# Eight experts' results per token: the scatter back to tokens in plain fp32 instead of two reduced parts

## The chip, the cores and the metric

The kernel runs on one core of a Trainium2 chip. The metric is device time in microseconds for one launch; lower is better. The kernel before was timed in three runs.

## The reference, cut to what matters

The model is two blocks of two layers each, over 256 tokens of width 1024, all in fp32. Every layer ends in a mixture of 16 experts, so there are four such stages. Two of them (numbers 0 and 1, from the first block) have experts of width 256 and multiply the sum by a gain vector; two (numbers 2 and 3) have experts of width 512 and no gain:

```python
# stages 0 and 1                                # stages 2 and 3
hg = einsum('td,edf->tef', t, w_gate)           for e in range(16):
hu = einsum('td,edf->tef', t, w_up)                 hdn = silu(t @ w_gate[e]) * (t @ w_up[e])
act = silu(hg) * hu * combine[..., None]            y = y + combine[:, e:e+1] * (hdn @ w_down[e])
y = einsum('tef,efd->td', act, w_down)
x = layer_norm(ALPHA * x + g2 * y, g, b)        h = layer_norm(ALPHA * h + y, g, b)
```

Each token has a weight in `combine` for two of the 16 experts and zero for the others. All four sums over experts feed a residual addition and a layer norm.

## The kernel before, in words

The experts' weights stream from HBM in slots of 2 MB, issued by SyncE one after another (L1629) into a ring of SBUF buffers; a slot is issued when TensorE has used the last one in the same buffer. A stage is a loop over 8 pairs of experts (`PAIRS`). A pair takes three slots in stages 0 and 1 (`fc` = 2, "narrow") and six in stages 2 and 3 (`fc` = 4, "wide"). Slots are issued in the order of use, and past the end of a stage into the next one.

For each expert up to 64 of its tokens (`CAP`) are gathered by a matmul with a 0/1 matrix (`gather`, L801, tokens in a high and a low reduced part, fp32r). TensorE then runs, per pair `p`: `up(p)` (L847, gate and up products of both experts, each a 64-column half of the array, fp32), the gather for a later pair (only for p < 6), the first half of `scatter(p - 1)` (L881), `flip_act(p)` (L872, transposes of the activations that VectorE has made at L2581), the second half of `scatter(p - 1)`, for even `p` the transposes of `spread_places` (L856), and `down(p)` (L899, fp32, again 64 columns per expert), which leaves 128 rows (64 of each expert) by 1024 columns in two PSUM banks. After the last pair comes `scatter(7)` alone.

`scatter` brings a pair's 128 rows back to 256 tokens: the 0/1 matrix `BACK` (128 rows by 256 tokens for each pair, copied from PSUM to `mt_sb` by VectorE, L2574) is the stationary operand, the pair's results are the moving one, and the sums over the pairs stay in four PSUM banks `acc[2 * n + t]`, `n` the half of the 1024 columns and `t` the half of the tokens. fp32r is a reduced fp32, so the results go in two parts:

```python
for n in ns:                                                     # L877
    pe.wait_ge(y_lo_ready, 2 * (before_pairs + p) + n + 1)
    for t in range(TT):
        for part in (Y_HI, Y_LO):
            ins = pe.matmul(acc[2*n+t], BACK[:, p, t*P:(t+1)*P], part[:, n, :], ...)   # L881
```

The parts are made after `down`, for each of the two halves `n`: in the narrow stages VectorE multiplies the bank in place by the gain (L2597); ScalarE copies the bank to `Y_HI` (L1799 for n = 0, L1804 for n = 1), which rounds it; VectorE subtracts (L2601) and leaves the rest in `Y_LO`. `half_summed` releases the half n = 0 while `down` still works on the half n = 1.

The order of all engines is written out by hand, with semaphores; there is no planner. After the last pair each engine has a branch that is not entered (`all_tokens`), then VectorE reads the `acc` banks in the residual addition (`residual_norm`, L2267, for t = 0 both halves with their statistics at L2214 and L2220, then t = 1), and ScalarE loads the table for the square root (L1675) and computes it (L1712).

Of the kernel before, what the change touches and what calls it, by code (L numbers as in the profile page):

```python
# [11 lines left out]
ALU = mybir.AluOpType  # L12
# [4 lines left out]
P = 128  # L17
# [151 lines left out]
def pair_slots(fc):  # L169

    return fc + fc // 2
# [84 lines left out]
def build(nc, x, consts, vecs, cols, rows, ln_vecs, stream, rel_rows, out):  # L256
    with ExitStack() as ctx:
# [8 lines left out]
        def sem(name):  # L266
            return ctx.enter_context(nc.semaphore(name))

        ring = [sb(f"ring{i}", SLOT) for i in range(RING)]
        x_sb, ln_sb = (sb(n, 2 * D) for n in ("x_sb", "ln_sb"))  # L270
        (xn_sb, xn_r), (ht_sb, ht_r), (mt_sb, mt_r) = (sb_twin(n, 2 * D) for n in ("xn_sb", "ht_sb", "mt_sb"))
        cst, cst_r = sb_twin("cst", N_CONST + 2 * D)
        vec, col = sb("vec", N_VECS - N_EARLY_VECS), sb("col", N_COLS - N_EARLY_COLS)
        gain_sb = cst[:, N_CONST:N_CONST + 2 * D]
# [74 lines left out]
        def cut(o, a, b):  # L349
# [18 lines left out]

        SEL = ht_r[:, :].rearrange("p (t n) -> p t n", t=TT)
        SEL_F = ht_r[:, :].bitcast(F32).rearrange("p (t n) -> p t n", t=TT)  # L370
        BACK = mt_r[:, :].rearrange("p (a t) -> p a t", a=PAIRS)
        X_HI = area_r[:, 0:2048].rearrange("p (t n) -> p t n", t=TT)
        X_LO = xn_r[:, :].rearrange("p (t n) -> p t n", t=TT)
        XG = [cut(2048 + 2048 * i, KD, 4 * CAP) for i in range(2)]
        SILU, ACTS, ACTT = area[:, 6144:6656], area[:, 6656:7168], area[:, 7168:7680]
        Y_HI, Y_LO = (area_r[:, 7680 + D * i:7680 + D * (i + 1)].rearrange("p (a n) -> p a n", a=2) for i in range(2))

        PARTS = area[:, 2048:2048 + T]
        COMB = cut(2048, NE, T)
# [55 lines left out]
            sem(n) for n in ("parts_summed", "parts_by_act", "logits_summed", "logits_made", "scores_made"))  # L435
        rows_split, tokens_scaled = sem("rows_split"), sem("tokens_scaled")
        counted, counts_read = sem("counted"), sem("counts_read")
        exp_ready, y_scaled = sem("exp_ready"), sem("y_scaled")
        chosen_ready, overflow_ready = sem("chosen_ready"), sem("overflow_ready")

        x_hi_ready, x_lo_ready = (sem(n) for n in ("x_hi_ready", "x_lo_ready"))
# [3 lines left out]
            sem(n) for n in ("comb_summed", "comb_slot_ready", "place_spread", "back_ready"))  # L445
        silu_ready, act_ready, act_flipped, act_t_ready = (
            sem(n) for n in ("silu_ready", "act_ready", "act_flipped", "act_t_ready"))
        half_summed, y_hi_ready, y_lo_ready = (
            sem(n) for n in ("half_summed", "y_hi_ready", "y_lo_ready"))

        def overflow_sems(name):

# [166 lines left out]
        def _(pe):  # L619
# [150 lines left out]
            def moe(number, fc):  # L770
# [104 lines left out]
                def scatter(p, ns=range(2)):  # L875

                    for n in ns:  # L877
                        pe.wait_ge(y_lo_ready, 2 * (before_pairs + p) + n + 1)
                        for t in range(TT):
                            for part in (Y_HI, Y_LO):  # L880
                                ins = pe.matmul(acc[2 * n + t][:, :], BACK[:, p, t * P:(t + 1) * P], part[:, n, :],  # L881
                                                start=p == 0 and part is Y_HI, stop=p == PAIRS - 1 and part is Y_LO)
                            if p == PAIRS - 1:
                                ins.then_inc(acc_filled, 1)

# [33 lines left out]
                def all_tokens():  # L919

                    steps = 2 * fc
                    pe.wait_ge(y_lo_ready, 2 * (before_pairs + PAIRS))
                    for t in range(TT):
                        pe.wait_ge(rest["rest_ready"], t + 1)
                        for half in range(2):
                            for k in range(4):
                                c = (4 * half + k) * P
                                ins = pe.transpose(work[2 + half][:, k * P:(k + 1) * P], XN[:, t, c:c + P], ident)
                        ins.then_inc(rest["steps_done"], 1)
                        pe.wait_ge(rest["comb_spread"], t + 1)  # L930
                    pe.wait_ge(rest["rest_ready"], TT + 1)
                    over_comb = route[:, 8 * 32:9 * 32].rearrange("p (t n) -> p t n", t=TT)
                    for b in range(PAIRS):
                        if b >= 2:
                            pe.wait_ge(rest["comb_spread"], TT + b - 1)
                        for i in range(2):
                            for t in range(TT):
                                ins = pe.matmul(work[b % 2][:, i * T + t * P:i * T + (t + 1) * P],
                                                over_comb[:, t, 2 * b + i:2 * b + i + 1].to_broadcast([P, P]), ident,
                                                start=True, stop=True)  # L940
                        ins.then_inc(rest["steps_done"], 1)
                    pe.wait_ge(rest["comb_spread"], TT + PAIRS)
                    with pe.Fori(0, PAIRS * steps) as i:
                        pe.wait_ge(rest["loaded"], i * (16 * (2 * fc + 1)) + 16 * (2 * fc + 1))
                        for half, w in enumerate((ALL_GATE, ALL_UP)):
                            for k in range(KD):
                                ins = pe.matmul(work[0][:, half * T:(half + 1) * T], w[:, k, :], HT[:, k, :],
                                                start=k == 0, stop=k == KD - 1)
                        ins.then_inc(rest["summed"], 1)
                        pe.wait_ge(rest["act"], i + 1)  # L950
                        for b in range(4):
                            n, t = b // 2, b % 2
                            ins = pe.matmul(acc[b][:, :], ALL_ACT[:, t * P:(t + 1) * P], ALL_DOWN[:, n * W:(n + 1) * W],
                                            start=False, stop=False)
                        ins.then_inc(rest["steps_done"], 1)

                for p in range(PAIRS):
                    up(p)
                    if p == 0:
                        wait_gathered(0)  # L960
                    if p < PAIRS - 2:
                        if p == 0:
                            banks = [work[3], work[2]]
                            pe.wait_ge(comb_slot_ready, 2 * number + 1)
                        else:
                            banks = [work[1], work[2]] if p % 2 else [work[2], work[3]]
                            pe.wait_ge(y_lo_ready, 2 * (before_pairs + p))
                        for h in range(2):
                            gather(p // 2 + 1, p % 2 * 2 + h, banks[h])
                    if p == 4:  # L970
                        pe.wait_ge(overflow_ready, C.seen(overflow_ready))
                        over = pe.value_load(overflow[0:1, 0:1], min_val=0, max_val=1)
                    if p == 1:
                        wait_acc_free()
                    if p:
                        scatter(p - 1, range(1))
                    flip_act(p)
                    if p:
                        scatter(p - 1, range(1, 2))
                    down(p)  # L980
# [660 lines left out]
        def _(act):  # L1641
# [120 lines left out]
            def moe(number, fc, func, scale, shift):  # L1762
# [21 lines left out]
                def pair(p):  # L1784
# [6 lines left out]
                        take_gathered(p // 2 + 1, p % 2 * 2, bank, 4 + 2 * p)  # L1791
                    act.wait_ge(act_flipped, before_pairs + p + 1)
                    act.activation(ACTT[:, 0:fc * P], work[0][:, 0:fc * P], ACT.Copy).then_inc(act_t_ready, 1)
                    banks = [work[3], work[2]] if p % 2 else [work[1], work[2]]
                    if number < DEPTH:
                        act.wait_ge(y_scaled, 2 * (before_pairs + p) + 1)
                    else:
                        act.wait_ge(half_summed, before_pairs + p + 1)
                    act.activation(Y_HI[:, 0, :], banks[0][:, :], ACT.Copy).then_inc(y_hi_ready, 1)  # L1799
                    if number < DEPTH:  # L1800
                        act.wait_ge(y_scaled, 2 * (before_pairs + p) + 2)
                    else:
                        act.wait_ge(*slot_free(s0 + (p + 1) * per_pair - 1))
                    act.activation(Y_HI[:, 1, :], banks[1][:, :], ACT.Copy).then_inc(y_hi_ready, 1)  # L1804

                def all_tokens():

# [386 lines left out]
        def _(dve):  # L2194
# [323 lines left out]
            def experts(number, fc, scale, shift, before_combine, combine_now, between=()):  # L2518
# [58 lines left out]
                def pair(p):  # L2577
# [10 lines left out]
                    if p == 1:  # L2588
                        slot_combs(2, PAIRS, work[1])
                    banks = [work[3], work[2]] if p % 2 else [work[1], work[2]]  # L2590
                    for n in range(2):
                        if number < DEPTH:
                            if n == 0:
                                dve.wait_ge(half_summed, before_pairs + p + 1)
                            else:
                                dve.wait_ge(*slot_free(SLOTS[MOE_NAMES[number]] + (p + 1) * pair_slots(fc) - 1))
                            dve.tensor_tensor(banks[n][:, :], banks[n][:, :], GAIN[:, 1, n * W:(n + 1) * W], ALU.mult)\  # L2597
                               .then_inc(y_scaled, 1)
                            dve.wait_ge(y_scaled, 2 * (before_pairs + p) + n + 1)
                        dve.wait_ge(y_hi_ready, 2 * (before_pairs + p) + n + 1)  # L2600
                        dve.tensor_tensor(Y_LO[:, n, :], banks[n][:, :], Y_HI[:, n, :], ALU.subtract).then_inc(y_lo_ready, 1)  # L2601

                def all_tokens():

# [636 lines left out]
```

## Time and profile before

| | |
|---|---|
| median of 3 runs (lowest to highest) | 1542.32 us (1539.61 to 1542.69) |
| the profiled execution, its own time | 1542.35 us |
| its span, first to last instruction | 1540.5 us |
| PE, PEld, DVE, ACT, POOL busy | 93%, 53%, 35%, 22%, 10% |
| mean DMA rate, HBM to SBUF | 299 GB/s |
| mean granted TensorE clock | 0.966 |

The profile comes from one execution. PE is TensorE's matmul side, PEld its loads of stationary operands, DVE is VectorE, ACT is ScalarE, SPq is SyncE's DMA queue. The granted clock is a share of full speed. Matmuls are pipelined and the end of each record is modelled, so the distance from start to start tells what one costs, and not its duration. An fp32 matmul of 512 columns stands in the trace as two records, an fp32r one as one.

### The profile page before, as it was taken

Reading aid. Unit: us, or ns where it says so; the run is one execution under the profiler, and the core shown is the slowest. Engines: PE = TensorE matmul, PEld = TensorE weight load, DVE = VectorE, ACT = ScalarE, POOL = GpSimd, SP = SyncE. Lnnn points to the kernel's source line nnn. Section 1 sums busy time; section 2 is a strip of 40 time slices with the busy share of each in tenths; the row PEclk is TensorE's granted clock in tenths of the full one; section 3 lists DMA queues with packets and bytes.
Section 4 is the critical chain, followed back from the end, with each engine's and each line's share of the span. In section 5 each row is a group of like instructions: output and inputs, shape, how many; then the busy total and the mean of one; then the engine's idle time right before and its main releaser. Section 6 shows DMA issues by size and latency. Waiting matters only on the chain.

```text
span 1540.5 us, 16133 instructions
## 1 busy us (share of the span) xinstructions
PE 1433.6 (93%) x6724; PEld 820.7 (53%) x6724; DVE 542.8 (35%) x1077; ACT 335.5 (22%) x732; POOL 147.8 (10%) x103
## 2 busy tenths in 40 slices
PE   6999999799899999879989998999988998999995
PEld 3686884354378788435436444434435764444432
DVE  2591245523565124542251133121014353312113
ACT  3103231321211323132123132101102342211111
POOL 1008820000002920000000000000000000000000
PEclk8999999899899999989989998999998999999998
DMA  9996352999667641399946558799999407799995
GB/s 377 412 383 253 132 205 113 372 399 428 245 240 287 265 157 63 135 385 394 426 178 241 207 219 327 322 427 428 427 428 408 166 0 326 288 430 427 428 428 239
DMA packets 36875, 462.55 MB, mean 300 GB/s; under 512 B 4120, under 2 KB 6440, under 8 KB 8216
## 3 DMA queue, kind: packets, MB, share of 16 engines
q1 hardware_dynamic: 34112, 448.91, 71.2%
q0 software_dynamic: 1648, 10.39, 1.7%
q10 hardware_dynamic: 1032, 2.10, 0.7%
q8 instruction: 57, 0.93, 0.2%
q14 instruction: 26, 0.21, 0.0%
HBM read 458.24 MB, written 3.15 MB: 299 GB/s over the span
## 4 chain that ended last, share of the span: by engine, by line
PE 86%; DVE 5%; DMA 5%; ACT 2%; issue 1%; SPq 0%; DVEq 0%; ACTq 0%
PE work L847 19%; PE work L654 13%; PE work L899 10%; PE work L637 8%; PE acc L654 7%; PE acc L637 5%; DMA ring<-in_stream 5%; PE work L801 5%; PE acc L881 3%; PE work L646 3%; PE work L1357 2%; PE acc L1502 2%; PE work L1148 1%; PE acc L1170 1%; DVE stat L2214 1%
## 5 line engine op out<-in xcount | busy, mean ns | idle before, releaser
L847 PE MATMUL work<-ring,area 128*64 128x512 f32 x864 | 196.5, 599 | 3.2 <-DMA ring<-in_stream 3.2
L847 PEld LDWEIGHTS work<-ring,area 128*64 128x64 f32 x864 | 63.5, 138 | 122.8 <-issue 117.8
L654 PE MATMUL work<-ht_sb,ring 128*128 128x256 f32 x576 | 126.3, 380 | 0.6 <-ACT ht_sb L1683 0.6
L654 PEld LDWEIGHTS work<-ht_sb,ring 128*128 128x128 f32 x576 | 109.0, 190 | 17.7 <-issue 2.3
L654 PE MATMUL acc<-ht_sb,ring 128*128 128x256 f32 x512 | 114.0, 381 | 0.0
L2581 DVE SCALAR_TENSOR_TENSOR area<-area,comb_slot,work 128x256 f32<-128x256 f32 (+1 forms) x32 | 19.7, 614 | 262.2 <-ACT area L1788 262.2
L654 PEld LDWEIGHTS acc<-ht_sb,ring 128*128 128x128 f32 x512 | 96.1, 190 | 14.8 <-issue 2.0
L637 PE MATMUL work<-ring,ht_sb 128*128 128x512 f32 (+1 forms) x224 | 95.3, 586 | 4.2 <-ACT ht_sb L1683 2.6
L847 PE MATMUL work<-area 128*64 128x512 f32 x400 | 90.7, 594 | 2.3 <-DMA area<-in_stream 2.3
L2601 DVE TENSOR_TENSOR area_r<-work,area_r 128x512 fp32r<-128x512 f32 x64 | 44.3, 692 | 137.7 <-ACT area_r L1799 109.7
L899 PE MATMUL work<-ring,area 128*64 128x512 f32 x384 | 87.5, 597 | 0.0
L1659 ACT ACTIVATE area<-work 128x512 f32<-128x512 f32 (+1 forms) x53 | 30.6, 591 | 235.3 <-PE work L654 117.4
L1788 ACT ACTIVATE area<-work 128x256 f32<-128x256 f32 (+1 forms) x32 | 15.7, 492 | 298.9 <-PE work L847 298.9
L505 POOL DMA_DIRECT2D ln_sb<-in_ln_vecs x8 | 4.5, 557 | 781.9 <-DMA early<-in_stream 444.5
L881 PE MATMUL acc<-area_r,mt_sb_r 128*128 128x512 f32 x256 | 73.5, 410 | 3.3 <-DVE area_r L2601 3.3
L637 PE MATMUL acc<-ring,mt_sb 128*128 128x512 f32 x160 | 71.4, 595 | 2.6 <-DVE mt_sb L2842 2.6
L637 PEld LDWEIGHTS work<-ring,ht_sb 128*128 128x128 f32 x224 | 45.8, 208 | 50.1 <-issue 44.3
L801 PE MATMUL work<-ht_sb_r,area_r 128*128 128x256 f32 x256 | 58.4, 312 | 4.5 <-DVE ht_sb_r L2531 4.5
L801 PEld LDWEIGHTS work<-ht_sb_r,area_r 128*128 128x128 f32 x256 | 42.5, 205 | 30.9 <-issue 28.5
L847 PEld LDWEIGHTS work<-area 128*64 128x64 f32 x400 | 28.8, 137 | 56.4 <-issue 51.7
L899 PE MATMUL work<-area 128*64 128x512 f32 x256 | 58.1, 595 | 0.0
L801 PE MATMUL work<-ht_sb_r,xn_sb_r 128*128 128x256 f32 x256 | 54.5, 297 | 0.0
(360 smaller groups left out, 1911.0 us busy)
## 6 DMA issues: line engine op xcount, KB each, us to landing
ring<-in_stream SPq DMA_DIRECT2D x136, 2048.0 KB, 13.0
area<-in_stream SPq DMA_DIRECT2D x46, 2048.0 KB, 12.0
cst<-in_stream SPq DMA_DIRECT2D x14, 2048.0 KB, 15.3
early<-in_stream SPq DMA_DIRECT2D x14, 2048.0 KB, 21.2
ln_sb<-in_ln_vecs POOLq DMA_DIRECT2D x8, 1024.0 KB, 11.6
rel_rows<-mt_sb ACTq DMA_DIRECT2D x1, 2048.0 KB
area<-in_stream SPq DMA_DIRECT2D x2, 1024.0 KB, 10.4
mt_sb<-in_stream SPq DMA_DIRECT2D x2, 1024.0 KB, 16.3
```

The costliest lines, as they stand in the source:

```text
L637: ins = pe.matmul(dst, src[:, k, t * P:(t + 1) * P], w[:, k, c0:c0 + n], start=k == 0, stop=k == KD - 1)
L646: ins = pe.matmul(dst, tokens[:, k, r, :], w[:, k, c0:c0 + n], start=k == 0, stop=k == KD - 1)
L654: ins = pe.matmul(dst, w[:, k, c0:c0 + n], src[:, k0 + k, :], start=k == 0, stop=k == ks - 1)
L801: ins = pe.matmul(bank[:, k * 4 * CAP:(k + 1) * 4 * CAP], x_part[:, t, c:c + P], SEL[:, t, double * 4 * CAP:(double + 1) * 4 * CAP], start ...
L847: ins = pe.matmul(banks[half][e * CAP:(e + 1) * CAP, :], tokens[:, k, at:at + CAP], w[:, e, half * W:(half + 1) * W], start=k == 0, stop=k ...
L881: ins = pe.matmul(acc[2 * n + t][:, :], BACK[:, p, t * P:(t + 1) * P], part[:, n, :], start=p == 0 and part is Y_HI, stop=p == PAIRS - 1 a ...
L899: ins = pe.matmul(banks[n][e * CAP:(e + 1) * CAP, :], ACTT[:, f * P + e * CAP:f * P + (e + 1) * CAP], w[:, i, e, n * W:(n + 1) * W], start ...
L1357: ins = pe.matmul(bank[:, :], HT[:, k, t * P:(t + 1) * P], w[:, k, :], start=k == 0, stop=k == KD - 1)
L1502: ins = pe.matmul(acc[2 * n + t][:, :], MT[:, k, t * P:(t + 1) * P], w[:, k, :], start=k == 0, stop=k == KD - 1)
L1659: act.activation(dst, src, func, scale=scale).then_inc(bank_drained[j % 4], 1)
L2581: dve.scalar_tensor_tensor(ACTS[:, 0:fc * P], SILU[:, 0:fc * P], comb_slot[:, p:p + 1], up, ALU.mult, ALU.mult).then_inc(act_ready, 1)
L2601: dve.tensor_tensor(Y_LO[:, n, :], banks[n][:, :], Y_HI[:, n, :], ALU.subtract).then_inc(y_lo_ready, 1)
```

## The change: one fp32 copy, one fp32 matmul

The results are no longer split. A tile `Y` in plain fp32 takes the place of `Y_HI` and `Y_LO`, `BACK` is kept in fp32, and `scatter` issues one fp32 matmul for each `n` and `t`. In the narrow stages VectorE multiplies from PSUM straight into `Y` for both halves and ScalarE has no part in it. In the wide stages ScalarE copies the half n = 0 and VectorE the half n = 1. The semaphores `y_scaled`, `y_hi_ready` and `y_lo_ready` give way to one for each half.

```diff
-        (xn_sb, xn_r), (ht_sb, ht_r), (mt_sb, mt_r) = (sb_twin(n, 2 * D) for n in ("xn_sb", "ht_sb", "mt_sb"))
+        (xn_sb, xn_r), (ht_sb, ht_r) = (sb_twin(n, 2 * D) for n in ("xn_sb", "ht_sb"))
+        mt_sb = sb("mt_sb", 2 * D)
-        BACK = mt_r[:, :].rearrange("p (a t) -> p a t", a=PAIRS)
+        BACK = tiles(mt_sb, PAIRS)
-        Y_HI, Y_LO = (area_r[:, 7680 + D * i:7680 + D * (i + 1)].rearrange("p (a n) -> p a n", a=2) for i in range(2))
+        Y = cut(7680, 2, W)
...
                     for n in ns:
-                        pe.wait_ge(y_lo_ready, 2 * (before_pairs + p) + n + 1)
+                        pe.wait_ge(y_ready[n], before_pairs + p + 1)
                         for t in range(TT):
-                            for part in (Y_HI, Y_LO):
-                                ins = pe.matmul(acc[2 * n + t][:, :], BACK[:, p, t * P:(t + 1) * P], part[:, n, :],
-                                                start=p == 0 and part is Y_HI, stop=p == PAIRS - 1 and part is Y_LO)
+                            ins = pe.matmul(acc[2 * n + t][:, :], BACK[:, p, t * P:(t + 1) * P], Y[:, n, :],
+                                            start=p == 0, stop=p == PAIRS - 1)
...
 ScalarE, pair(p):
-                    banks = [work[3], work[2]] if p % 2 else [work[1], work[2]]
-                    if number < DEPTH:
-                        act.wait_ge(y_scaled, 2 * (before_pairs + p) + 1)
-                    else:
+                    if number >= DEPTH:
                         act.wait_ge(half_summed, before_pairs + p + 1)
-                    act.activation(Y_HI[:, 0, :], banks[0][:, :], ACT.Copy).then_inc(y_hi_ready, 1)
-                    if number < DEPTH:
-                        act.wait_ge(y_scaled, 2 * (before_pairs + p) + 2)
-                    else:
-                        act.wait_ge(*slot_free(s0 + (p + 1) * per_pair - 1))
-                    act.activation(Y_HI[:, 1, :], banks[1][:, :], ACT.Copy).then_inc(y_hi_ready, 1)
+                        act.activation(Y[:, 0, :], work[3 if p % 2 else 1][:, :], ACT.Copy).then_inc(y_ready[0], 1)
...
 VectorE, pair(p):
-                    for n in range(2):
-                        if number < DEPTH:
-                            if n == 0:
-                                dve.wait_ge(half_summed, before_pairs + p + 1)
-                            else:
-                                dve.wait_ge(*slot_free(SLOTS[MOE_NAMES[number]] + (p + 1) * pair_slots(fc) - 1))
-                            dve.tensor_tensor(banks[n][:, :], banks[n][:, :], GAIN[:, 1, n * W:(n + 1) * W], ALU.mult)\
-                               .then_inc(y_scaled, 1)
-                            dve.wait_ge(y_scaled, 2 * (before_pairs + p) + n + 1)
-                        dve.wait_ge(y_hi_ready, 2 * (before_pairs + p) + n + 1)
-                        dve.tensor_tensor(Y_LO[:, n, :], banks[n][:, :], Y_HI[:, n, :], ALU.subtract).then_inc(y_lo_ready, 1)
+                    if number < DEPTH:
+                        dve.wait_ge(half_summed, before_pairs + p + 1)
+                        dve.tensor_tensor(Y[:, 0, :], banks[0][:, :], GAIN[:, 1, 0:W], ALU.mult).then_inc(y_ready[0], 1)
+                    dve.wait_ge(*slot_free(SLOTS[MOE_NAMES[number]] + (p + 1) * pair_slots(fc) - 1))
+                    if number < DEPTH:
+                        dve.tensor_tensor(Y[:, 1, :], banks[1][:, :], GAIN[:, 1, W:2 * W], ALU.mult).then_inc(y_ready[1], 1)
+                    else:
+                        dve.tensor_copy(Y[:, 1, :], banks[1][:, :]).then_inc(y_ready[1], 1)
```

The gathers for later pairs and the branch `all_tokens` wait on the new semaphores at the same places.

## Rows read from the trace of the kernel before

**Rows 1.** Busy time by stretch: us, five engines with records, PEclk, DMA share, GB/s.

```profile
284.00:410.00 126.00, 123.70 (x625) 58.96 (x624) 40.62 (x77) 25.22 (x50) 0.00 (x0) 0.99 0.95 388
...
1001.00:1141.00 140.00, 136.14 (x664) 57.70 (x660) 22.36 (x31) 16.52 (x29) 0.00 (x0) 1.00 1.01 428
```

**Rows 2.** Timeline of PE, narrow stage 0: start, us, line, operands, records [idle before].

```profile
328.95 1.09 PE L881 MATMUL acc<-area_r,mt_sb_r 128*128 128x512 f32 x4
329.88 0.38 PE L872 MATMUL work<-cst,area 128*128 128x128 f32 x2
330.01 1.17 PE L881 MATMUL acc<-area_r,mt_sb_r 128*128 128x512 f32 x4
331.02 0.60 PE L856 MATMUL work<-cst,ht_sb_r 128*128 128x128 f32 x4
331.55 3.65 PE L899 MATMUL work<-area 128*64 128x512 f32 x16
335.04 3.60 PE L847 MATMUL work<-area 128*64 128x512 f32 x16
```

**Rows 3.** Timeline of PEld, a projection after stage 0 (plain fp32, full array).

```profile
424.62 0.19 PEld L637 LDWEIGHTS work<-ring,ht_sb 128*128 128x128 f32 x1 [0.24 <-issue]
425.05 0.19 PEld L637 LDWEIGHTS work<-ring,ht_sb 128*128 128x128 f32 x1 [0.24 <-issue]
...
427.20 0.19 PEld L637 LDWEIGHTS work<-ring,ht_sb 128*128 128x128 f32 x1 [0.24 <-issue]
```

**Rows 4.** Timeline of PE, stage 0: pairs 5 and 7, then the last scatter.

```profile
373.62 1.09 PE L881 MATMUL acc<-area_r,mt_sb_r 128*128 128x512 f32 x4
...
375.79 3.65 PE L899 MATMUL work<-ring,area 128*64 128x512 f32 x16
...
399.49 1.19 PE L881 MATMUL acc<-area_r,mt_sb_r 128*128 128x512 f32 x4
...
401.87 3.65 PE L899 MATMUL work<-ring,area 128*64 128x512 f32 x16
...
408.06 1.20 PE L881 MATMUL acc<-area_r,mt_sb_r 128*128 128x512 f32 x4 [0.83 <-DVE area_r L2601]
```

**Rows 5.** Timeline of all engines, end of stage 0: VectorE.

```profile
407.32 0.69 DVE L2601 TENSOR_TENSOR area_r<-work,area_r 128x512 fp32r<-128x512 f32 x1 [0.73 <-ACT area_r L1804]
...
409.25 0.67 DVE L2267 SCALAR_TENSOR_TENSOR x_sb<-x_sb,acc 128x512 f32<-128x512 f32 x1
```

**Rows 6.** Timeline of PE, wide stage 2: pair 6 and the up matmuls of pair 7.

```profile
1115.94 1.19 PE L881 MATMUL acc<-area_r,mt_sb_r 128*128 128x512 f32 x4
1117.48 0.66 PE L872 MATMUL work<-cst,area 128*128 128x128 f32 x4 [0.35 <-DVE area L2581]
...
1118.91 0.60 PE L856 MATMUL work<-cst,ht_sb_r 128*128 128x128 f32 x4
...
1122.92 3.60 PE L899 MATMUL work<-area 128*64 128x512 f32 x16
...
1141.58 3.65 PE L847 MATMUL work<-ring,area 128*64 128x512 f32 x16 [1.24 <-DMA ring<-in_stream]
```

**Rows 7.** Timeline of SyncE's queue, stage 2: issues of slots.

```profile
970.99 0.33 SPq L1629 DMA_DIRECT2D cst<-in_stream  x1
...
997.44 0.33 SPq L1629 DMA_DIRECT2D ring<-in_stream  x1
```

**Rows 8.** Timeline of all engines, end of stage 2.

```profile
1153.63 0.60 ACT L1799 ACTIVATE area_r<-work 128x512 fp32r<-128x512 f32 x1 [5.63 <-PE work L899]
...
1155.23 1.19 PE L881 MATMUL acc<-area_r,mt_sb_r 128*128 128x512 f32 x4
...
1157.91 0.67 DVE L2267 SCALAR_TENSOR_TENSOR x_sb<-x_sb,acc 128x512 f32<-128x512 f32 x1
...
1159.34 0.21 DVE L2220 BATCH_NORM_AGGREGATE mean_var<-stat 128x2 f32<-128x12 f32 x1
1161.16 1.28 ACT L1675 ACT_TABLE_LOAD   x1 [5.22 <-issue]
```

More of the change, by code:

```diff
@@ L437, in build @@
         counted, counts_read = sem("counted"), sem("counts_read")
-        exp_ready, y_scaled = sem("exp_ready"), sem("y_scaled")
+        exp_ready = sem("exp_ready")
         chosen_ready, overflow_ready = sem("chosen_ready"), sem("overflow_ready")
@@ L447, in build @@
             sem(n) for n in ("silu_ready", "act_ready", "act_flipped", "act_t_ready"))
-        half_summed, y_hi_ready, y_lo_ready = (
-            sem(n) for n in ("half_summed", "y_hi_ready", "y_lo_ready"))
+        half_summed = sem("half_summed")
+        y_ready = [sem("y_first_ready"), sem("y_second_ready")]
         def overflow_sems(name):
@@ L921, in all_tokens @@
                     steps = 2 * fc
-                    pe.wait_ge(y_lo_ready, 2 * (before_pairs + PAIRS))
+                    for n in range(2):
+                        pe.wait_ge(y_ready[n], before_pairs + PAIRS)
                     for t in range(TT):
@@ L966, in moe @@
                             banks = [work[1], work[2]] if p % 2 else [work[2], work[3]]
-                            pe.wait_ge(y_lo_ready, 2 * (before_pairs + p))
+                            for n in range(2):
+                                pe.wait_ge(y_ready[n], before_pairs + p)
                         for h in range(2):
```

## The prediction, made before the changed kernel ran

> **What bounds the kernel now.** I read the busy shares by stretch first, then TensorE's timeline inside a stage, then the chain at the end of a stage and the queue of the weights. The shares by stretch show TensorE with records in 123.70 of the 126 us of stage 0, at a granted clock of 0.99 (its 2.4 GHz level), while VectorE is busy for 40.62 us and ScalarE for 25.22 us [rows 1]. So in a narrow stage the copies and subtractions that the change removes are not what the stage waits for: TensorE is. In the wide stage 2 the transfers run at 428 GB/s with a DMA share of 1.01 from 1001 to 1141 us [rows 1], and TensorE is busy nearly as long. There both are close to being the bound, and the reader has to see who is late last.
>
> The timeline tells that. In the narrow stage the block from the first scatter half to the next operation holds no idle time: four fp32r matmuls from 328.95 to 329.88, the transposes until 330.01, four more until 331.02, which is 2.07 us in all [rows 2]. In the wide stage 2, up to the end of pair 6 TensorE is not held by weights. Only in the up matmuls of pair 7 is it: from the start of the last down slot of pair 6 (1122.92) to the start of the last up slot of pair 7 (1141.58) there are 18.66 us [rows 6], and four slots of 16 records stand in it, of 3.49 us each as 331.55 to 335.04 shows [rows 2], so 13.96. The missing 4.7 us are waits for weights. Stage 3 repeats this, with the same numbers within 0.1 us.
>
> **The matmuls of scatter, the large term.** Eight fp32r matmuls for each pair (two halves of columns, two of tokens, two parts) become four plain fp32 ones of the same shape, 128 rows by a 128-column stationary operand by 512 columns. An fp32r matmul costs 0.93 / 4 = 0.23 us from start to start [rows 2]. The trace has a plain fp32 matmul of just this shape, the projection at L637: its records follow each other every 0.43 us, 2.58 us for six [rows 3], and the stationary load of 0.19 us before each is hidden in that step. Two records are one matmul, so it costs 0.86 us. The pair's scatter goes from 8 x 0.23 = 1.86 to 4 x 0.86 = 3.44 us: **+1.58 us**. The transposes between the halves (0.13) and the edge behind the second (1.01 - 0.93 = 0.08) stay, and the block becomes 3.65 us.
>
> Some blocks are longer now, because TensorE waits a little in them, and the longer scatter fills that time. Odd pairs go on to `down` and wait for ScalarE's copy of the transposed activations: pair 5's block is 373.62 to 375.79, 2.17 us, so +1.48. Pair 7 has no gather in front of the scatter to cover the making of the activations: 399.49 to 401.87, 2.38 us, so +1.27 [rows 4]. I take 1.54 for each of the pairs 1 to 5 and 1.27 for pairs 6 and 7: 7.70 + 2.54 = 10.2 us in a narrow stage.
>
> In the wide stage the transposes are four. Pairs 1 to 5 get the same 1.54 each. In pair 6 the first half starts at 1115.94 and the transposes wait for VectorE's activations until 1117.48: 1.54 us, where four matmuls need 0.93; two fp32 matmuls need 1.72, so this half grows by only 0.18. The second half with its edge goes from 1.0 to 1.8. That is +0.9 or 1.0 [rows 6]; I take 0.9, for pair 7 too, whose block waits alike.
>
> The Trainium skill (FP8 and Floating Point Precision, section TensorE Precision Notes) says that true fp32 needs four passes through the array, while the reduced form reads the operand truncated. On that rule alone two reduced passes against four full ones is +1.71 us for each pair (512 columns, eight matmuls, at the 2.4 GHz level), an estimate from the page, some 3 us more over the kernel than the rows give. The rows have it slightly cheaper, because an fp32r matmul here takes 0.23 us and not 0.213.
>
> **What waits for weights give back, wide stages only.** Before the up matmuls of pair 7 six scatters have run, 5 x 1.54 + 0.9 = 8.6 us later than now. The weights need not be later, since their queue is the bound: a 2 MB slot takes 2.097 MB / 428 GB/s = 4.9 us [rows 1], six a pair 29.4. TensorE's pair stays below that after the change: 6 x 3.49 = 20.9 for the slots, the block of 3.65 with two more transposes, and a gather of 16 fp32r matmuls of 256 columns, half of 0.23 each, 1.9: about 27, an estimate from rows 2. What could make them later is a queue that runs dry, since a slot is issued when TensorE frees a buffer. The closest point is early: six slots are issued from 970.99 on and the next at 997.44 [rows 7], the first issue after a grown scatter, which moves to 999.0. The six need 29.4 us from 971 on, until about 1000.4, and more by the time from issue to first byte; so the queue stays fed by a margin of some 1.4 us, and after that the margin grows with each pair. I therefore take the whole 4.7 us as given back. The bounds are 0 (each transfer slips with the buffer that it waits for) and 4.7.
>
> **The end of a stage.** Before, scatter(7) waited for the chain multiply, copy, subtract of each half. In stage 0 the last subtraction ends at 408.01 [rows 5], scatter starts its second half at 408.06 [rows 4], and VectorE adds that half for t = 0 at 409.25 [rows 5]. After the change the down matmuls still end at 401.87 + 3.49 = 405.36 [rows 4]. The first half of `Y` has been ready since about 404.5 (`down`'s first half ends at 403.6, and one VectorE pass of 0.69 and a drain follow), so scatter starts at once: `acc` for n = 0, t = 0 is full 0.86 later plus a drain (I allow 0.2), for n = 1, t = 0 at 405.36 + 1.72 + 0.86 + 0.2 = 408.14. The second half of `Y` takes one VectorE pass of 0.69 us, like the subtraction [rows 5], from about 405.5; it is ready at 406.2, before TensorE wants it at 407.08. So the second addition goes from 409.25 to 408.14, **-1.1 us**, and then the norm follows as now. Later the t = 1 half is not late: its last matmul ends at 408.80.
>
> In stage 2 the chain is shorter now (no multiply): scatter starts at 1155.23 and the second addition at 1157.91 [rows 8]. After: 1155.23 + 1.72 + 0.86 + 0.2 = 1158.01, **+0.1**. But then ScalarE's table load is late: mean and variance are there at 1159.55, and the load starts only at 1161.16, after 5.22 us in which the profile shows nothing for ScalarE to wait for [rows 8]. ScalarE's last work before it, the copy of the half n = 1, ends at 1155.94. This goes to VectorE, and ScalarE's last work becomes the copy of n = 0, which ends at 1154.23 [rows 8], 1.7 us earlier. If the 5.2 us run from there, the load and the root come 1.7 us earlier, all on the path: -1.7. If they end at a fixed event, 0. I take -1.7.
>
> The Trainium skill (Runtime: NRT & Kernel Launch, section Instruction fetch mechanics) says that a taken branch out of the fetched window forces a fetch from memory before the engine goes on; ScalarE jumps over the untaken overflow code just there. By that rule the 5.2 us start when ScalarE arrives; no run here yet shows it. With a fixed event instead the sum would be 1.7 us higher.
>
> **Edits at nothing.** The cast of `BACK` (L2574) becomes a copy of the same size beside the same work; the removed ScalarE and VectorE passes in mid-stage lie under the next up matmuls, which last 2 x 3.49 = 7.0 us in a narrow pair. VectorE holds its queue at the wait for the end of `down` as before, behind it stands only the next pair's product, which waits for that pair's up anyway. No DMA is added, and nothing moves on SyncE's queue. If VectorE's pass were late in the end chain, up to 0.69 us for each stage would return.
>
> **The sum.** Narrow stages: 10.2 - 1.1 = 9.1 each, 18.2 for two. Wide stages: 7.7 + 0.9 - 4.7 + 0.9 + 0.1 = 4.9 each, 9.8 for two. ScalarE's table: -1.7. Together +26.3 us. On the profiled execution's own 1542.35 us, which is the median of the runs within 0.1, that is **1568.7 us**, 1.7% slower.
>
> **The rivals.**
> - *The transfers slip too.* The queue of weights runs dry after 997.44 and each slot waits for the later TensorE, so nothing is given back: 2 x 4.7 = +9.4, 1578. For it: every issue waits for TensorE. Against: the margin above, and 140 us of full rate.
> - *Not slower: plain fp32 at the price of the experts' matmuls.* The rows of the same 128x512 moving shape at L899 follow each other every 3.49 / 16 = 0.22 us [rows 2]. If the fp32 scatter ran at that step, a pair's eight records would cost 1.75 instead of 1.86 us; each of the 28 scatters inside a loop gains 0.1 us (those before pair 7's wait in the wide stages give it back to the weights, 12 of them), so -1.6. In the narrow stages' ends VectorE alone is the limit: `Y` ready at 406.2, then an addition, statistics of 0.69 and the second addition at 407.7, -1.5 each, -3.0. With the table's -1.7 that is 1536. It decides at a step of about 0.25 us. Against it: those rows have 64-column stationary operands, whose two experts run side by side, and L637 with 128 columns shows 0.43 [rows 2, 3].
> - *The narrow stages are bound by transfers.* With a share of 0.95 in stage 0 [rows 1] the scatters there might hide: only 9.8 - 1.7 remain, 1550. Against: no matmul of these stages waits for weights, and a slower TensorE frees the queue rather than loading it.
>
> **How the numbers follow.** Forecast 0.80, transfers slip 0.10, the cheap step 0.04, hidden in narrow stages 0.03, something dearer than 1581 (such as a lower granted clock) 0.03. A difference of 0.2% (3 us) is about what a measurement of this kernel can tell from no change. Faster 0.04 is the second rival, same 0.02 is taken from the edge of the third, slower 0.94. The forecast's own range is 1563 to 1573: the ends and the table may be off by 3, the pairs by 0.1 us each. With the slip inside, the range is 1560 to 1580.
>
> **What would show it.** Right: 256 records of scatter at 0.43 us steps; blocks of 3.65 us in stage 0; no wait for weights in pair 7 of stages 2 and 3, and the DMA rate unchanged at 428; the second addition about 2.8 us after the last down matmul. Wrong: scatter steps near 0.22, or waits for weights that stay at 4.7 with longer blocks, or gaps in the transfers after 997.

## The result, and the profile after

The changed kernel takes 1569.36 us (median of 4 runs, 1568.18 to 1570.88), the kernel before 1542.51 us beside it: a ratio of 1.0179, 95% interval 1.0161 to 1.0196. The forecast was 1568.7 us, inside 1560 to 1580. The profiled execution is the slowest of the four (1570.88 us), with a span of 1569.1 us; steps taken from its trace therefore sum to some 1.7 us more than the medians differ by.

The busy times of the page after, and the group of scatter (line, operation, operands, count | busy, mean ns | idle before):

```profile
PE 1479.8 (94%) x6724; PEld 815.2 (52%) x6724; DVE 511.6 (33%) x1029; ACT 306.6 (20%) x684; POOL 147.6 (9%) x103
L881 PE MATMUL acc<-area,mt_sb 128*128 128x512 f32 x256 | 121.0, 597 | 0.0
```

VectorE and ScalarE have lost 60 us of work together, and the kernel is 27 us longer. TensorE still has 256 records for scatter, now two for each of 128 matmuls. The means by record (410 ns before, 597 now) are durations with modelled ends; what counts is the step. TensorE's timeline after, the same block as in [rows 2]:

```profile
331.63 1.88 PE L881 MATMUL acc<-area,mt_sb 128*128 128x512 f32 x4
...
335.28 0.60 PE L857 MATMUL work<-cst,ht_sb_r 128*128 128x128 f32 x4
```

From 331.63 to 335.28 there are 3.65 us, where it was 2.07. The loads of the stationary operand in the first half, on PEld after, show the step, as in [rows 3]:

```profile
332.06 0.19 PEld L881 LDWEIGHTS acc<-area,mt_sb 128*128 128x128 f32 x1 [0.24 <-issue]
332.49 0.19 PEld L881 LDWEIGHTS acc<-area,mt_sb 128*128 128x128 f32 x1 [0.24 <-issue]
```

0.43 us from load to load: the price read from the projection holds for scatter.

Pair 7 and the last scatter of stage 0 after, on PE [rows 4], then VectorE at that end [rows 5]:

```profile
409.97 1.98 PE L881 MATMUL acc<-area,mt_sb 128*128 128x512 f32 x4
411.79 0.38 PE L873 MATMUL work<-cst,area 128*128 128x128 f32 x2
412.01 1.88 PE L881 MATMUL acc<-area,mt_sb 128*128 128x512 f32 x4
413.82 3.65 PE L899 MATMUL work<-ring,area 128*64 128x512 f32 x16
417.41 3.70 PE L881 MATMUL acc<-area,mt_sb 128*128 128x512 f32 x8
```

```profile
417.53 0.69 DVE L2590 TENSOR_TENSOR area<-work,cst 128x512 f32<-128x512 f32 x1 [1.02 <-PE work L899]
418.57 0.69 DVE L2261 SCALAR_TENSOR_TENSOR x_sb<-x_sb,acc 128x512 f32<-128x512 f32 x1 [0.35 <-PE acc L881]
...
420.29 0.69 DVE L2261 SCALAR_TENSOR_TENSOR x_sb<-x_sb,acc 128x512 f32<-128x512 f32 x1 [0.30 <-PE acc L881]
```

The block of pair 7 takes 3.85 us. The last scatter runs through without a wait, and VectorE's multiplication of the second half by the gain lies beside it. The second addition comes 2.88 us after scatter's first record (417.41 to 420.29); before, the second half of scatter was held until 408.06.

Stage 2 after, on PE: pair 6 and the up matmuls of pair 7, which had waits for weights in [rows 6]:

```profile
1144.11 1.98 PE L881 MATMUL acc<-area,mt_sb 128*128 128x512 f32 x4
...
1148.09 0.60 PE L857 MATMUL work<-cst,ht_sb_r 128*128 128x128 f32 x4
...
1152.10 3.60 PE L899 MATMUL work<-area 128*64 128x512 f32 x16
...
1165.84 3.60 PE L848 MATMUL work<-ring,area 128*64 128x512 f32 x16
```

1152.10 to 1165.84 is 13.74 us, and it was 18.66: no wait is left. The transfers did not slow down. The stretch of stage 2 at full rate (columns as in [rows 1]), and SyncE's issues at the closest point of the queue [rows 7]:

```profile
1025.00:1165.00 140.00, 140.00 (x652) 54.36 (x650) 16.79 (x24) 13.04 (x23) 0.00 (x0) 1.00 1.01 428
```

```profile
991.41 0.33 SPq L1631 DMA_DIRECT2D cst<-in_stream  x1
...
1019.35 0.33 SPq L1631 DMA_DIRECT2D ring<-in_stream  x1
```

The gap between these issues grew from 26.45 to 27.94 us, by one grown scatter, and stayed under the 29.4 us that the six slots in it need.

The end of stage 2 after, ScalarE and VectorE [rows 8]:

```profile
1178.86 0.60 ACT L1798 ACTIVATE area<-work 128x512 f32<-128x512 f32 x1 [6.43 <-PE work L899]
...
1184.05 1.28 ACT L1677 ACT_TABLE_LOAD   x1 [4.59 <-issue]
...
1184.79 0.21 DVE L2214 BATCH_NORM_AGGREGATE mean_var<-stat 128x2 f32<-128x12 f32 x1
```

The table load starts 3.6 us after scatter's first record (1180.46), where it was 5.9.

Both kernels have the same order of matmuls on TensorE, so each start can be set against its counterpart. The difference of the starts, step by step (profiled executions, us):

| step | before to after | forecast |
|---|---|---|
| up to the first scatter of stage 0 | +1.1 | 0 |
| blocks of pairs 1 to 7, stage 0 / stage 1 | +10.9 / +10.8 | +10.2 each |
| end of stage 0 / stage 1, to the next stage's transposes | -0.9 / -0.9 | -1.1 each |
| between stages 0 and 1; behind stage 1 | +0.2; -2.0 | 0 |
| first up matmuls of stage 2 / stage 3 | +1.2 / +1.1 | 0 |
| blocks of pairs 1 to 5, stage 2 / stage 3 | +7.75 / +7.74 | +7.7 each |
| block of pair 6, stage 2 / stage 3 | +1.0 / +1.0 | +0.9 each |
| waits for weights in pair 7 | -5.0 / -5.0 | -4.7 each |
| block of pair 7 | +1.0 / +1.0 | +0.9 each |
| end of stage 2 (addition and table load) / of stage 3 | -2.3 / +0.2 | -1.6 / +0.1 |
| between stages 2 and 3 | -0.5 | 0 |
| sum | +28.5 | +26.3 |

### The profile page after: what moved, and what is told of

It reads as the page before. It is cut to its first block, busy times and chain, and to the rows that moved or that the text cites. A ratio compares the mean times of both kernels' runs of the same rounds, so it can differ in the third digit from the quotient of the medians.

```text
span 1569.1 us, 16005 instructions
## 1 busy us (share of the span) xinstructions
PE 1479.8 (94%) x6724; PEld 815.2 (52%) x6724; DVE 511.6 (33%) x1029; ACT 306.6 (20%) x684; POOL 147.6 (9%) x103
## 4 chain that ended last, share of the span: by engine, by line
PE 90%; DVE 5%; DMA 3%; ACT 1%; issue 1%; SPq 0%; DVEq 0%
PE work L848 21%; PE work L655 12%; PE work L899 11%; PE work L638 7%; PE acc L655 7%; PE acc L881 7%; PE acc L638 5%; PE work L802 5%; DMA ring<-in_stream 3%; PE work L647 3%; PE work L1359 2%; PE acc L1504 2%; PE work L1150 1%; PE acc L1172 1%; DVE stat L2208 1%
## 5 line engine op out<-in xcount | busy, mean ns | idle before, releaser
L881 PE MATMUL acc<-area,mt_sb 128*128 128x512 f32 x256 | 121.0, 597 | 0.0
L881 PEld LDWEIGHTS acc<-area,mt_sb 128*128 128x128 f32 x256 | 44.0, 190 | 42.3 <-issue 42.3
```

## The experiments

In four of them a function `plain(number, p)` picks, by stage and pair, which pairs go in plain fp32 as in the changed kernel; the others keep the two reduced parts. `BACK` is then stored in fp32r and read in either form, and one semaphore counts both halves.

```diff
+                            if plain(number, p):
+                                ins = pe.matmul(acc[2 * n + t][:, :], BACK[:, p, t * P:(t + 1) * P], Y[:, n, :], ...)
+                            else:
+                                for part in (Y_HI, Y_LO):
+                                    ins = pe.matmul(acc[2 * n + t][:, :], BACK_R[:, p, t * P:(t + 1) * P], part[:, n, :], ...)
```

**The wide stages alone changed** (`plain` is `number >= DEPTH`).

> Stages 0 and 1 as before (two reduced parts), stages 2 and 3 in plain fp32. Theory (the extra time is TensorE's time in scatter; in the wide stages the first 5.0 us of it are taken from waits for weights): each wide stage gets 7.75 + 1.0 - 5.0 + 1.0 us, less the shorter end of stage 2 (about 2.3), so about +7 us over the kernel before, 1549 to 1551, and the scatter blocks of stages 0 and 1 are 2.07 us again. Rival A (the transfers slip with TensorE and give nothing back): +17, 1559. Rival B (the wide stages hide their scatters altogether, the narrow ones pay everything): within 1 us of before, 1542 to 1543.

Measured: 1548.41 us against 1542.88, ratio 1.0038 (1.0024 to 1.0053). That is 5.5 us, a little under the theory's 7 (1549 to 1551) and far from both rivals. The narrow block is back at 2.08 us (327.67 to 329.75), on PE of this kernel:

```profile
327.67 1.09 PE L898 MATMUL acc<-area_r,mt_sb_r 128*128 128x512 f32 x4
...
329.75 0.60 PE L869 MATMUL work<-cst,ht_sb_r 128*128 128x128 f32 x4
```

Start by start against the kernel before, each wide stage again loses its waits for weights (-5.0) and gains 7.7 + 1.0 + 1.0 in its blocks. The trace is that of the fastest of its four runs (1544.34 us, the others 1548.1 to 1548.9), and it shows shifts where nothing was changed too; they are taken up in the part on why the prediction was right.

**The narrow stages alone changed** (`plain` is `number < DEPTH`).

> Stages 2 and 3 as before, stages 0 and 1 in plain fp32. Theory: 10.8 us for the pairs of a narrow stage less 0.9 at its end, twice, +19.8 us, 1561 to 1563; no wait for weights in stages 0 and 1 before or after, and 5 us of waits for weights in pair 7 of stages 2 and 3 as before. Rival A (half of the added time lies in the wide stages): +13, 1556. Rival B: +27, 1569.

Measured: 1561.75 us, ratio 1.0122 (1.0107 to 1.0136), 18.9 us, the theory's size. In stage 2 TensorE waits for weights as before, in the list of its waits (engine, line, releaser: us, times, longest):

```profile
PE work L860 <- DMA ring<-in_stream: 1.5, 2, 1.2
PE work L860 <- DMA cst<-in_stream: 1.3, 1, 1.3
PE work L860 <- DMA area<-in_stream: 1.1, 1, 1.1
```

The two halves of the change add up to 24.4 us, where the whole gave 26.9; the rest is within what single runs of a kernel differ by (up to 5 us among those of one experiment).

**One reduced matmul in place of one plain one.** The low part is left out.

```diff
-        BACK = tiles(mt_sb, PAIRS)
+        BACK = mt_r[:, :].rearrange("p (a t) -> p a t", a=PAIRS)
-        Y = cut(7680, 2, W)
+        Y = area_r[:, 7680:7680 + D].rearrange("p (a n) -> p a n", a=2)
```

> The changed kernel with Y and the 0/1 matrix in fp32r: one reduced matmul where it has one plain fp32 one; the low part of the results is left out of the sums. Copies, waits and engines are those of the changed kernel. Theory (the passes of scatter are the price): in stages 0 and 1 each block falls from 3.65 to about 1.1 us, -17 us a stage; in the wide stages up to pair 7 only some 4 us can be gained, since the waits for weights return and grow to about 16 us, and about 2 us behind that; 1521 to 1526 in all. Rival (the time comes from the new hand-over, VectorE alone in the narrow stages, and not from the passes): stays above 1560.

Measured: 1524.81 us, ratio to the kernel before 0.9881 (0.9867 to 0.9896), 44.6 us under the changed kernel, whose hand-over it shares. The rival, that the new hand-over costs the time, falls. The narrow block is 1.35 us, and in stage 2 TensorE now waits for weights from pair 6 on (PE of this kernel, a block of stage 0 and two up slots of pair 6):

```profile
327.62 0.63 PE L880 MATMUL acc<-area_r,mt_sb_r 128*128 128x512 f32 x2
...
328.97 0.63 PE L856 MATMUL work<-cst,ht_sb_r 128*128 128x128 f32 x4
```

```profile
1086.84 3.65 PE L847 MATMUL work<-ring,area 128*64 128x512 f32 x16
1091.74 3.65 PE L847 MATMUL work<-ring,area 128*64 128x512 f32 x16 [1.24 <-DMA ring<-in_stream]
```

4.90 us from slot to slot is the transfer's own time for 2 MB. But the waits listed against DMA in stage 2 sum to 7.0 us, some 8.5 by the starts, and not to the 16 that I expected. By the starts the six blocks ahead of these slots fall by some 12.5 us together, since waits for VectorE's and ScalarE's copies now stand inside them, and some 3.8 us of this only bring TensorE back to the transfers, behind which the changed kernel had fallen. The seven blocks of a narrow stage fall by 15.0 us and not by 17. So the total came out as expected while its parts did not. One more wait, `[2.65 <-issue]`, stands before the last scatter and is told below.

**The last pair alone in plain fp32**, in stages 0 to 2 (`plain` is `p == PAIRS - 1 and number <= DEPTH`).

> Two reduced parts for all pairs, but the last pair of stages 0, 1 and 2 in one plain fp32 copy; stage 3 as before. Theory (the shorter chain of copies at the end of a stage is worth more than the dearer matmuls there, since nothing else is left for TensorE): -0.9 us in each narrow stage, -2.3 in stage 2 (of it 1.7 from ScalarE being free earlier for its table), together -4, 1537 to 1539.5, faster than both kernels. Rival (the ends only moved because the whole schedule did, or the four dearer matmuls cost as much as the chain saves): 1541 to 1544.

Measured: 1536.6 us, ratio 0.9964 (0.9952 to 0.9976), just under the expected 1537 to 1539.5 and faster than both kernels with both parts kept in the loops. The end of stage 0 is like that of the changed kernel, PE and VectorE of this kernel:

```profile
405.70 3.70 PE L894 MATMUL acc<-area,mt_sb_r 128*128 128x512 f32 x8
...
408.58 0.69 DVE L2286 SCALAR_TENSOR_TENSOR x_sb<-x_sb,acc 128x512 f32<-128x512 f32 x1 [0.30 <-PE acc L894]
```

Start by start the ends give -0.9 each in stages 0 and 1 and -2.4 in stage 2, 4.2 together, as expected. The two profiled executions stand 6.8 us apart (last copy at 1537.36 before, at 1530.57 here). The rest of that, to 0.1 us, lies between stages 0 and 1 (-1.8) and behind stage 1 (-2.0), less +1.1 at the start of stage 2: places where nothing was changed and where TensorE's granted clock differs (told below).

**Who makes the last copy of stage 2.** The kernel of the last experiment, with both halves copied by VectorE (first two lines), and with both copied by ScalarE (the other two; VectorE's `tensor_copy` goes):

```diff
-                        act.activation(Y[:, 0, :], work[3 if p % 2 else 1][:, :], ACT.Copy).then_inc(y_ready, 1)
+                        dve.tensor_copy(Y[:, 0, :], banks[0][:, :]).then_inc(y_ready, 1)
...
+                        act.wait_ge(*slot_free(s0 + (p + 1) * per_pair - 1))
+                        act.activation(Y[:, 1, :], work[2][:, :], ACT.Copy).then_inc(y_ready, 1)
```

> As e3_last_plain, with both halves of stage 2's last pair copied by VectorE, so that ScalarE's last work there is the copy of the transposed activations, some 6 us earlier. Theory (the 4.6 to 5.2 us before ScalarE's table load run from the moment it is done): the load is over before mean and variance are there, the root follows them within 0.2 us, and stage 2's end gains another 0.4 us; 1535 to 1538 in all, like e3_last_plain. Rival (the load waits for an event of its own, at a fixed distance from the end of the down matmuls): the load starts 3.7 us behind the last down matmul as in the kernels so far, and nothing moves.

> As e3_last_plain, with both halves of stage 2's last pair copied by ScalarE, whose last work then ends 0.8 us behind the last down matmul, as in the kernel before. Theory: the table load starts again about 5.4 us behind the last down matmul, 1.7 us later than in e3_last_plain, and the first transposes of the next stage come 1.7 us later. Rival (fixed event): the load stays at 3.7 us behind it.

With VectorE alone: 1535.11 us, ratio 0.9951 (0.9932 to 0.9969), in trace 0.4 us earlier behind stage 2. With ScalarE alone, one run: 1542.3 us, of which 4.1 us over the run with the copies shared lie before stage 0 already; the transposes behind stage 2 come 2.1 us later than with the copies shared. ScalarE in the two, VectorE's version first:

```profile
1143.60 0.60 ACT L1810 ACTIVATE area<-work 128x512 f32<-128x512 f32 x1 [1.53 <-PE work L885]
1148.66 1.28 ACT L1692 ACT_TABLE_LOAD   x1 [4.46 <-issue]
...
1156.00 0.29 ACT L1729 ACTIVATE std<-mean_var,cst 128x1 f32<-128x1 f32 x1 [5.84 <-DVE mean_var L2236]
```

```profile
1155.07 0.60 ACT L1825 ACTIVATE area<-work 128x512 f32<-128x512 f32 x1 [1.12 <-PE work L916]
1160.66 1.28 ACT L1692 ACT_TABLE_LOAD   x1 [5.00 <-issue]
```

The load follows ScalarE's last work by 4.46 and 5.00 us, though that work ends 7.2 us before the first record of the last scatter in the one and 0.7 behind it in the other. A fixed event is excluded.

**The changed kernel once more.**

> The changed kernel once more, unchanged, to see which differences outside the experts' loops come back. Theory (these follow from where TensorE's clock rises after an idle stretch): the scatter blocks are 3.65 us and the waits for weights 0 again; the +1.1 us at the start of stages 2 and 3 and the -1.5 us behind stage 1 come back if they hang on the schedule, and change if they are chance. Time 1566 to 1572.

Measured: 1568.98 us, a span of 1567.2. Against the first trace of the changed kernel all differences lie before stage 0 (-1.75 us by the middle of the first attention); behind it no matmul moves by more than 0.25 us. The granted clock shows why (rows as in [rows 1], the last column but two), in the first trace and then in this one:

```profile
148.00:153.00 5.00, 5.00 (x32) 3.21 (x31) 2.14 (x5) 1.50 (x5) 4.92 (x2) 0.66 1.01 429
148.00:153.00 5.00, 5.00 (x39) 3.79 (x38) 2.91 (x6) 2.53 (x9) 4.92 (x2) 1.00 0.99 423
```

So the +1.1 us before stage 0 was chance, and the +1.2, +1.1 and -2.0 us around stages 1 to 3 came back in a second run of the same kernel.

## Why the prediction was right

**Scatter's price** held in size and place. 0.43 us a record gave a block of 3.65 us, and 3.65 was measured in pairs 2 and 4. The one-part kernel, with the same hand-over and half the records, shows that it is TensorE's time in these matmuls that costs.

**The blocks with waits in them** were the mis-sized term: 10.8 instead of 10.2 us a narrow stage. Pairs 1 to 5 gave +1.58 each where 1.54 was taken, pairs 6 and 7 +1.48 where 1.27 was. The step was "odd pairs go on to `down` and wait for ScalarE's copy", and the fall to +1.27 for pair 7, taken for pair 6 too. Of the extra time in these blocks most is not a wait that a longer scatter fills. In the changed kernel it stands again: the second half of pair 7 lasts 412.01 to 413.82, 1.81 instead of 1.72, and the first 1.82. These 0.1 us appear where TensorE goes from 64-column matmuls to full-array ones or back, and not at the full-array neighbours. The Trainium skill (TensorEngine Tiling (Array Packing), section Key Properties) says that changing the tiling mode drains the engine; the 0.1 us at each change agrees with it, though no run here isolates it.

**The waits for weights** were given back whole, -5.0 where 4.7 was taken, since the four slots last 13.74 us and not 13.96; the transfers stayed at 428 GB/s, and the queue's margin was as worked out. The rival of slipping transfers is refuted by the trace after and by the experiment with the wide stages alone.

**The ends of the narrow stages** gave -0.9 for -1.1. The same 0.1 us, left out there, stands at the two edges of the last scatter: its first record comes 3.59 us after `down`'s (413.82 to 417.41) where 3.49 was taken, and the second addition 2.88 us after that where 2.78 was. The 0.2 us allowed for the drain fit.

**ScalarE's table** gave 2.3 and not 1.7, since the gap itself was 0.6 us shorter (4.59 for 5.22). That it starts when ScalarE is done was shown by moving its last work both ways. The +0.1 us of the second addition, which the sum adds beside it, counted for nothing: mean and variance are there at 1185.00, and the load ends at 1185.33.

**Not forecast** were the shifts outside the experts' loops. They nearly cancel, +1.2 us in sum. In the traces the terms sum to 28.5 us where 26.3 was forecast, and the medians differ by 26.9; that the forecast came within 0.7 us of the median is luck in part. The shifts behind stage 1 and at the start of stage 2 lie in stretches where TensorE's clock rises after idle time. Granted clock in these, before, then after:

```profile
946.00:951.00 5.00, 5.00 (x28) 2.10 (x26) 3.09 (x12) 0.00 (x0) 0.00 (x0) 0.97 0.41 151
797.00:806.00 9.00, 9.00 (x15) 3.70 (x16) 7.67 (x13) 1.61 (x6) 0.25 (x1) 0.67 0.01 2
```

```profile
965.00:970.00 5.00, 5.00 (x19) 1.59 (x18) 3.09 (x12) 0.24 (x1) 0.00 (x0) 0.71 0.47 195
818.00:826.00 8.00, 7.92 (x15) 3.60 (x16) 7.20 (x11) 1.36 (x5) 0.00 (x0) 0.80 0.01 2
```

Stage 2 began at 0.97 and now at 0.71; the projection behind stage 1 ran at 0.67 and now at 0.80. Both have TensorE at its lower level of 1.2 GHz for another part of the stretch. Such a shift needs no other order of work: the kernel with the wide stages alone changed does in stages 0 and 1 what the kernel before does, and yet its blocks of stage 1 start 4.9 us sooner, where those of stage 0 start 1.3 us sooner. One place on that way, between the two stages, before and then in that kernel:

```profile
527.00:535.00 8.00, 6.29 (x37) 4.33 (x38) 3.62 (x8) 4.19 (x17) 7.73 (x5) 0.79 0.92 346
524.00:532.00 8.00, 6.09 (x52) 4.60 (x49) 4.41 (x10) 4.34 (x17) 7.72 (x6) 1.00 0.90 344
```

The kernel with the last pair alone in plain fp32 has 1.00 at this place too, and most of its -1.8 us between stages 0 and 1 arises there. What sets the moment of a rise or a fall stays open.

## What to carry to other kernels

Where TensorE is the bound, as in these stages, two reduced-precision matmuls (0.46 us) beat one plain fp32 one (0.86 us), and the copies saved on idle engines pay for nothing; price such a trade by the step from start to start of the same shape and the same number of stationary columns. The copies do count where a chain stands alone, at the end of a stage: there the plain fp32 form of the last pair alone gained 4.2 us of 1542 by the steps in the traces (the times fell by 0.4 to 0.5%, with the shifts elsewhere). Where a stage ends with waits for a saturated transfer, count those waits first, since they take up added compute without a trace in the total.

## What the runs showed of the hardware that was not expected

ScalarE stood still for 4.46 to 5.22 us before its table load at stage 2's end in all nine runs, beginning when its last work was done. In each of them one packet of a queue that the profile calls instruction (q14, 8 KB) starts within this time, 2.8 to 3.5 us after ScalarE's last work and 1.7 to 1.8 us ahead of the load. The list of the DMA queues (packets, MB, share) has it with VectorE alone in the window 1146.9 to 1147.1 and with ScalarE alone in 1158.9 to 1159.1, in the same words:

```profile
q14 instruction: 1, 0.01, 9.7%
```

At the end of stage 3 ScalarE stood still for 1.8 to 2.0 us (3.6 in the one-part kernel) before the same load, again with such a packet 1.5 to 1.7 us ahead of it; in stages 0 and 1 for under 0.1 us. In the one-part kernel, which has 128 records fewer on TensorE, TensorE stood still for 2.65 us ahead of the last scatter of stage 2, which the other eight traces do not show:

```profile
1142.22 2.08 PE L880 MATMUL acc<-area_r,mt_sb_r 128*128 128x512 f32 x4 [2.65 <-issue]
```

Both places stand behind the branch that is not entered. A packet of the other instruction queue (q8, 16 KB) lies in TensorE's gap too, at 1139.7, but in the kernel before one starts 0.2 us behind the first record of that scatter and there is no gap; so this wait stays open. The Trainium skill (Runtime: NRT & Kernel Launch, section Instruction fetch mechanics) says that a taken branch whose target lies outside the fetched window stalls until it is fetched; ScalarE's gap with the packet in it agrees, though the profile does not say for which engine a packet is, and no run moved the branch itself.
